# A fused two-block fp32 kernel: the loads, the row scaling and the first two weight panels of its opening phase are reordered

### What is the reference?

```python
meta = jnp.broadcast_to(meta_tokens[None], (B, N_META, D_MODEL))
h = jnp.concatenate([meta, x], axis=1)              # 16 + 256 rows of 2048
u = rms_norm(h, norm_mix_pre[i])                    # row scale, then a gain per column
...
u = h @ w_in + b_in                                 # conformer_conv: 2048 -> 4096
a, g = jnp.split(u, 2, axis=-1)
u = a * jax.nn.sigmoid(g)
u = depthwise_conv(u, w_dw) + b_dw; u = silu(layer_norm(u)); u = u @ w_out + b_out
h = h + rms_norm(u, norm_mix_post[i])
h = h + rms_norm(swiglu(rms_norm(h, norm_ffn_pre[i])), norm_ffn_post[i])
...
h = second_block(h[:, N_META:])                     # gated mixers, a 16-expert router, a last norm
```

### What was edited?

SyncE issues the two halves of `x`, then panels 0 and 1, then the taps, then panels 2 and 3 and the weights `wst`; the router's weights `wr` go behind the first four panels of the next product, on SyncE's queue instead of ScalarE's. The seven small vectors are issued by ScalarE. The meta rows' sum of squares moves from ScalarE to VectorE. The rows are scaled on VectorE in four chunks of 512 columns, the first two ahead of its loop and the others inside it, instead of whole halves on ScalarE and VectorE. Only the first tile of small vectors is turned at the start; the five tiles with the taps are turned after panel 1. TensorE multiplies a tile of ones by itself 20 times before it waits for the small vectors, and 10 times after each half of `x` has landed. Its loop does the transposes of step k and, from step 6 on, the products of step k-6 for panel 0; the last six steps of panel 0 alternate with the first six of panel 1, then come the low products of panel 0 and the rest of panel 1. ScalarE rounds panels 0 and 1 at its steps 4 and 10, instead of ahead of and behind its loop.

```diff
@@ -339,19 +343,21 @@
             for t in range(TOK):
                 sp.dma_start(h[:, t, :], x[0, t * P:(t + 1) * P, :]).then_inc(x_in[t], 16)
-            for src, at in ((norm_mix_pre, V_PRE), (conv_b_in, V_BIN), (conv_b_dw, V_BDW), (conv_ln_g, V_LG),
-                            (conv_ln_b, V_LB), (norm_ffn_pre, V_FPRE), (norm_mix_g_2, V_MIX2)):
-                r = src.rearrange("a (k p) -> (a k) p", p=P)
-                sp.dma_start(vst[at:at + r.shape[0], 0, :], r).then_inc(vec_in, 16)
+            w_in = conv_w_in[0]
+            def first_panel(s):
+                m, g = divmod(s, 2)
+                panel(0, s, columns(w_in, g * D + m * P), P, first=True)
+            first_panel(0)
+            first_panel(1)
             taps = conv_w_dw[0].rearrange("t (k p) -> (t k) p", p=P)
             for q in range(4):
                 r = min(P, TAPS * KT - q * P)
                 sp.dma_start(vst[0:r, 1 + q, :], taps[q * P:q * P + r, :]).then_inc(vec_in, 16)
             sp.dma_start(vst[0:3 * CT, 5, :], conv_w_2[0].rearrange("t (k p) -> (t k) p", p=P)).then_inc(vec_in, 16)
-            w_in = conv_w_in[0]
-            for s in range(4):
-                m, g = divmod(s, 2)
-                panel(0, s, columns(w_in, g * D + m * P), P, first=True)
+            first_panel(2)
+            first_panel(3)
+            sp.dma_start(wst, sgu_w_s_2[0].rearrange("h i j -> i h j")).then_inc(ws_in, 16)
             with sp.Fori(1, B // 4) as r:
                 n = r * 4
                 for s in range(4):
...
@@ -362,6 +368,9 @@
                     sp.dma_start(dst, columns(w_in, n * (P // 2) + (g * D + m * P))).then_inc(raw_in[slot], 16)
             for s in range(4):
                 panel(B, s, rows_of(conv_w_out[0], s * P), D)
+            sp.dma_start(wr[:, :, 0:GROUPS], w_router_group_2[0].rearrange("(k p) g -> p k g", p=P)).then_inc(wr_in, 16)
+            sp.dma_start(wr[:, :, GROUPS:GROUPS + EXPERTS],
+                         w_router_expert_2[0].rearrange("(k p) g -> p k g", p=P)).then_inc(wr_in, 16)
             with sp.Fori(1, (KT) // 4) as r:
                 j = r * 4
                 for s in range(4):
...
@@ -526,33 +535,30 @@
             a.dma_start(gB[0:META, :], meta_tokens).then_inc(meta_in, 16)
+            for src, at in ((norm_mix_pre, V_PRE), (conv_b_in, V_BIN), (conv_b_dw, V_BDW), (conv_ln_g, V_LG),
+                            (conv_ln_b, V_LB), (norm_ffn_pre, V_FPRE), (norm_mix_g_2, V_MIX2)):
+                r = src.rearrange("a (k p) -> (a k) p", p=P)
+                a.dma_start(vst[at:at + r.shape[0], 0, :], r).then_inc(vec_first, 16)
             a.wait_ge(var_ready, 3)
             warm(2)
-            a.wait_ge(x_in[0], 16)
-            squares(h[:, 0, :], 0)
-            a.wait_ge(meta_in, 16)
-            squares(gB[0:META, :], 2, META)
-            a.wait_ge(x_in[1], 16)
-            squares(h[:, 1, :], 1)
-            a.wait_ge(ssq_ready, 3)
+            for t in range(TOK):
+                a.wait_ge(x_in[t], 16)
+                squares(h[:, t, :], t)
+            a.wait_ge(ssq_ready, 2)
+            a.wait_ge(meta_sq, 2)
             root(st[:, SS:SS + 3], st[:, RT:RT + 3], 1.0 / D, st[:, EPS_AT:EPS_AT + 1])
-            a.wait_ge(scale_ready, 1)
-            fn(tmp[:, 0, :], h[:, 0, :], ACT.Copy, scale=st[:, RS:RS + 1]).then_inc(xn_ready, 1)
-            hi(0, 0)
-            a.dma_start(wst, sgu_w_s_2[0].rearrange("h i j -> i h j")).then_inc(ws_in, 16)
-            a.dma_start(wr[:, :, 0:GROUPS], w_router_group_2[0].rearrange("(k p) g -> p k g", p=P)).then_inc(wr_in, 16)
-            a.dma_start(wr[:, :, GROUPS:GROUPS + EXPERTS],
-                        w_router_expert_2[0].rearrange("(k p) g -> p k g", p=P)).then_inc(wr_in, 16)
             a.wait_ge(vec_ready, 1)
             for k in range(KT):
+                if k == 4:
+                    hi(0, 0)
+                if k == 10:
+                    hi(0, 1)
                 a.wait_ge(turned, k + 1)
                 fn(xTA[:, k, 0:TM], ps[:, k % 4, 0:TM], ACT.Copy,
                    scale=vcol[:, V_PRE + k:V_PRE + k + 1]).then_inc(xhi_ready, 1)
-            hi(0, 1)
             def a_group(g):
...
@@ -931,21 +937,38 @@
             V.memset(st[:, EPS_AT:EPS_AT + 1], RMS_EPS).then_inc(var_ready, 1)
             V.memset(st[:, LN_EPS_AT:LN_EPS_AT + 1], LN_EPS).then_inc(var_ready, 1)
+            v.wait_ge(var_ready, 1)
+            v.wait_ge(meta_in, 16)
+            V.tensor_tensor(tmp[0:META, 1, :], gB[0:META, :], gB[0:META, :], ALU.mult).then_inc(meta_sq, 1)
+            v.wait_ge(meta_sq, 1)
+            V.reduce_sum(st[0:META, SS + 2:SS + 3], tmp[0:META, 1, :], AX_X).then_inc(meta_sq, 1)
             v.wait_ge(vec_turned, 1)
-            V.tensor_copy(flat(vT[:, 0:4, :]), ps[:, 0, :])
-            V.tensor_copy(vT[:, 4, 0:TAPS * KT - 3 * P], ps[:, 1, 0:TAPS * KT - 3 * P])
-            V.tensor_copy(vT[:, 5, 0:3 * CT], ps[:, 1, P:P + 3 * CT]).then_inc(vec_ready, 1)
+            V.tensor_copy(vT[:, 0, :], ps[:, 7, 0:P]).then_inc(vec_ready, 1)
             v.wait_ge(root_ready, 1)
             V.reciprocal(st[:, RS:RS + 3], st[:, RT:RT + 3]).then_inc(scale_ready, 1)
             v.wait_ge(scale_ready, 1)
-            V.tensor_scalar(tmp[:, 1, :], h[:, 1, :], st[:, RS + 1:RS + 2], None, ALU.mult).then_inc(xn_ready, 1)
-            V.tensor_scalar(gB[0:META, :], gB[0:META, :], st[0:META, RS + 2:RS + 3], None, ALU.mult).then_inc(xn_ready, 1)
+            def scaled(c):
+                at = c * BANK
+                for t, done in enumerate((x0_ready, x1_ready)):
+                    V.tensor_scalar(tmp[:, t, at:at + BANK], h[:, t, at:at + BANK], st[:, RS + t:RS + t + 1],
+                                    None, ALU.mult).then_inc(done, 1)
+            V.tensor_scalar(gB[0:META, 0:BANK], gB[0:META, 0:BANK], st[0:META, RS + 2:RS + 3], None, ALU.mult).then_inc(xn_ready, 1)
+            scaled(0)
+            V.tensor_scalar(gB[0:META, BANK:D], gB[0:META, BANK:D], st[0:META, RS + 2:RS + 3], None, ALU.mult).then_inc(xn_ready, 1)
+            scaled(1)
             for k in range(KT):
+                if k in (4, 8):
+                    scaled(k // 4 + 1)
                 v.wait_ge(xhi_ready, k + 1)
                 V.scalar_tensor_tensor(out=xTA[:, k, TM:2 * TM], in0=ps[:, k % 4, 0:TM],
                                        scalar=vcol[:, V_PRE + k:V_PRE + k + 1], in1=xTA[:, k, 0:TM],
                                        op0=ALU.mult, op1=ALU.subtract).then_inc(xlo_ready, 1)
+            v.wait_ge(vec_turned, 2)
+            V.tensor_copy(flat(vT[:, 1:5, :])[:, 0:TAPS * KT], ps[:, 7, 0:TAPS * KT])
+            V.tensor_copy(vT[:, 5, 0:3 * CT], ps[:, 6, 0:3 * CT]).then_inc(vec_ready, 1)
             v.sem_inc(glu_done, 2)
             v.wait_ge(pad_ready, 1)
...
@@ -1543,34 +1566,75 @@
             pe.wait_ge(ident_ready, 1)
             pe.wait_ge(ones_ready, 2)
-            pe.wait_ge(vec_in, 16 * 12)
-            for r in range(6):
+            def keep_busy(count, bank):
+                for _ in range(count):
+                    mm(ps[:, bank, 0:P], ones[:, :], ones[:, :], start=True, stop=True)
+            keep_busy(20, 6)
+            pe.wait_ge(vec_first, 16 * 7)
+            tr(ps[:, 7, 0:P], vst[:, 0, :], ident[:, :]).then_inc(vec_turned, 1)
+            pe.wait_ge(x_in[0], 16)
+            keep_busy(10, 6)
+            pe.wait_ge(x_in[1], 16)
+            keep_busy(10, 6)
+            def hi_products(k, slot):
+                w = whi[:, slot, k * P:(k + 1) * P]
+                mm(ps[:, 4 + slot, 0:TM], w, xTA[:, k, 0:TM], start=(k == 0), stop=False)
+                mm(ps[:, 4 + slot, 0:TM], w, xTA[:, k, TM:2 * TM], start=False, stop=False)
+            def lo_products(slot):
+                pe.wait_ge(lo_pool, slot + 1)
+                for k in range(KT):
+                    i = mm(ps[:, 4 + slot, 0:TM], wlo[:, slot, k * P:(k + 1) * P], xTA[:, k, 0:TM],
+                           start=False, stop=(k == KT - 1))
+                i.then_inc(mm_done, 1)
+            pe.sem_inc(pe_taps, 2)
+            LAG = 6
+            pe.wait_ge(vec_ready, 1)
+            for k in range(KT):
+                if k >= 4:
+                    pe.wait_ge(xlo_ready, k - 3)
+                if k % 4 == 0:
+                    pe.wait_ge(xn_ready, 1 if k == 0 else 2)
+                    pe.wait_ge(x0_ready, k // 4 + 1)
+                    pe.wait_ge(x1_ready, k // 4 + 1)
+                b = ps[:, k % 4, :]
+                tr(b[:, 0:META], gB[0:META, k * P:(k + 1) * P], ident[0:META, 0:META])
+                for t in range(TOK):
+                    i = tr(b[:, META + t * P:META + (t + 1) * P], tmp[:, t, k * P:(k + 1) * P], ident[:, :])
+                i.then_inc(turned, 1)
+                if k == LAG:
+                    pe.wait_ge(hi_ready, 1)
+                if k >= LAG:
+                    hi_products(k - LAG, 0)
+            pe.wait_ge(hi_ready, 2)
+            for k in range(KT - LAG, KT):
```

(68 more changed lines are left out.)

### What did one profiled run look like?

How to read it: one execution, slowest core, us unless ns; L and a number is a source line. 1 busy time by engine, 2 the same in 40 slices (tenths; PEclk the granted TensorE clock), 3 DMA queues, 4 the chain that set the end, 5 groups by cost and what they waited for, 6 DMA issues and landing times.

```text
span 2421.3 us, 34706 instructions
## 1 busy us (share of the span) xinstructions
PE 2314.5 (96%) x12053; PEld 1970.3 (81%) x12053; DVE 1590.7 (66%) x1775; ACT 1278.2 (53%) x1246; POOL 174.3 (7%) x67
## 2 busy tenths in 40 slices
PE   6999897999999999997999999999979999999997
PEld 5999686888888878886888888887857777778775
DVE  1899676555555544445576654476458888888887
ACT  4444346555555544445443444544346676767775
POOL 3767000000000000000020000000000000000000
PEclk9999898999999999999999999999979999999998
DMA  7655255666667655555566666654519989999994
GB/s 178 170 158 156 78 182 152 188 189 191 191 181 194 186 166 191 191 191 191 154 184 186 171 191 191 191 174 167 194 58 341 354 304 369 323 342 355 314 369 185
DMA packets 494081, 510.86 MB, mean 211 GB/s; under 512 B 12205, under 2 KB 407109, under 8 KB 475077
## 3 DMA queue, kind: packets, MB, share of 16 engines
q1 hardware_dynamic: 487732, 503.68, 65.4%
q0 software_dynamic: 1104, 5.78, 0.7%
q10 hardware_dynamic: 5200, 0.82, 0.2%
HBM read 508.15 MB, written 2.10 MB: 211 GB/s over the span
## 4 chain that ended last, share of the span: by engine, by line
PE 87%; DVE 5%; ACT 3%; issue 2%; DMA 1%; SPq 0%; ACTq 0%; DVEq 0%
PE ps L1722 23%; PE ps L1662 17%; PE ps L1727 12%; PE ps L1855 8%; PE ps L1871 7%; PE ps L1859 4%; PE ps L1553 3%; PE ps L1554 3%; PE ps L1595 3%; ACT whi L513 2%; PE ps L1757 2%; DVE wlo L920 2%; DMA raw<-in_w_exp_up 1%; PE ps L1836 1%; DVE ps L978 1%
## 5 line engine op out<-in xcount | busy, mean ns | idle before, releaser
L920 DVE TENSOR_TENSOR wlo<-raw,whi 128x2048 fp32r<-128x2048 f32 x444 | 1017.5, 2292 | 337.3 <-ACT whi L513 335.9
L513 ACT ACTIVATE whi<-raw 128x2048 fp32r<-128x2048 f32 x476 | 911.6, 1916 | 533.7 <-PE ps L1662 220.4
L1722 PE MATMUL ps<-xT,whi 128*128 128x512 f32 x2688 | 647.4, 392 | 7.3 <-DVE xT L1255 3.8
L1722 PEld LDWEIGHTS ps<-xT,whi 128*128 128x128 f32 x2688 | 494.6, 189 | 103.5 <-issue 4.0
L1727 PEld LDWEIGHTS ps<-xT,wlo 128*128 128x128 f32 x2688 | 347.3, 191 | 15.6 <-DVE wlo L920 1.2
L1727 PE MATMUL ps<-xT,wlo 128*128 128x256 f32 x2688 | 351.8, 283 | 0.8 <-DVE wlo L920 0.8
L1662 PE MATMUL ps<-whi,act 128*128 128x512 f32 x1168 | 283.5, 396 | 3.2 <-ACT act L613 3.2
L1662 PEld LDWEIGHTS ps<-whi,act 128*128 128x128 f32 x1168 | 223.8, 192 | 52.7 <-ACT act L613 3.7
L1855 PE MATMUL ps<-whi,moe_r 128*128 128x512 f32 x1024 | 258.3, 394 | 6.0 <-ACT whi L513 6.0
L688 ACT ACTIVATE wk<-ps 128x256 f32<-128x256 f32 x184 | 68.8, 383 | 353.1 <-PE ps L1727 352.7
L1855 PEld LDWEIGHTS ps<-whi,moe_r 128*128 128x128 f32 x1024 | 191.5, 189 | 49.6 <-ACT whi L513 7.6
(11 more groups left out here) (253 smaller groups left out, 1707.5 us busy)
## 6 DMA issues: line engine op xcount, KB each, us to landing
raw<-in_w_in SPq DMA_DIRECT2D x72, 1024.0 KB, 5.5
raw<-in_w_exp_gate SPq DMA_DIRECT2D x64, 1024.0 KB, 5.4
raw<-in_w_exp_up SPq DMA_DIRECT2D x64, 1024.0 KB, 5.5
raw<-in_w_exp_down SPq DMA_DIRECT2D x64, 1024.0 KB, 4.9
raw<-in_ffn_w_gate SPq DMA_DIRECT2D x44, 1024.0 KB, 5.6
raw<-in_ffn_w_up SPq DMA_DIRECT2D x44, 1024.0 KB, 5.6
raw<-in_ffn_w_down SPq DMA_DIRECT2D x44, 1024.0 KB, 4.8
raw<-in_conv_w_in SPq DMA_DIRECT2D x32, 1024.0 KB, 6.3
```

The lines of the kernel that those rows point to most:

```text
L513: fn(whi[:, s % 2, :], raw[:, s % RING, :], ACT.Copy).then_inc(hi_ready, 1)
L920: V.tensor_tensor(wlo[:, s % 2, :], raw[:, s % RING, :], whi[:, s % 2, :], ALU.subtract).then_inc(lo_ready, 1)
L1722: mm(ps[:, bank, :], whi[:, s % 2, at:at + P], xT5[:, k0 + k, :], start=(k == 0), stop=False)
```

### How fast was the old version?

| what | value |
|---|---|
| time, median of 3 | 2423.39 us (2423.36 to 2424.99) |
| profiled execution, its own time | 2423.37 us |
| span of the profiled execution | 2421.3 us |
| granted TensorE clock, mean over the span | 0.976 |
| busy: PE, PEld, DVE, ACT, POOL | 96%, 81%, 66%, 53%, 7% |
| the chain that ended last, by engine | PE 87%, DVE 5%, ACT 3%, issue 2%, DMA 1% |
| first 40th of the span (0 to 60.5 us), busy tenths | PE 6, PEld 5, DVE 1, ACT 4, POOL 3, DMA 7 |

### What was expected?

The prediction took the first 52 us, without overlap, to set the shift of the TensorE-paced rest: 51.5 - 36 = 15.5 us less, taken as 14, giving 2409.4 us, range 2403 to 2419.

### What happened to the run time?

New time over old: 0.9969, so close to no change.

The change took the time from 2424.99 us to 2415.43 us (medians of 13 runs each, 2417.77 to 2430.57 and 2410.55 to 2420.87). The ratio is 0.9969 with a 95% interval of 0.9960 to 0.9978: 7.5 us less, between 5.3 and 9.7. (The two medians lie 9.6 us apart, which is inside that interval.) The span went from 2421.3 to 2413.2 us. The forecast of 2409.4 us had the direction; it wanted 14 us, and by the ratio there were about half as many.

What follows compares the result with a forecast made beforehand.

Steps and rivals of the forecast that it cites:

- it wanted 14 us: Whole kernel: 15.5 us less by the sum, taken as 14 for a partly lost clock or a late panel.
- the shift carries to the end: Behind panel 1's end at 51.55 us: later stages run on TensorE's pace, so the shift carries almost whole.
- TensorE's pace in the loop: Opening loop: if the ones-matmuls raised the clock, VectorE paces the 16 steps, which end near 25 us.
- VectorE's 0.50 us: Opening loop: VectorE's time per step, 16 x 0.50 = 8 us, taken as the pace at the raised clock.
- forecast 36 us: End of the opening: after 25 us, 9.5 us of high and low products and about 1.5 us of taps' turn.
- a possible loss of a part: TensorE may lose the higher clock for part of the loop; with a late panel, the reason for 14, not 15.5.
- the transposes near 13 us: Start of the loop: x's second half done near 11 us, scaled chunks follow, first transposes near 13 us.
- its own terms of 8 and 3 us: The sixteen steps: 8 us at VectorE's pace and about 3 us of scaling beside them.
- the forecast's counter-case: Opening: ones-matmuls at the lower clock hold TensorE until about 19 us, panel 1 ends near 50; 2430 us; slower 0.05.

### Why the prediction had the direction right and the size wrong

**Where the gain comes from.** The change starts TensorE's useful work sooner, and the whole kernel behind it moves up. The first product came at 19.88 us instead of 25.22, panel 2's first product at 43.87 us instead of 51.55, and the last rounding of the first product at 240.39 us instead of 248.04. The largest part that a run shows by itself is that ScalarE no longer issues the router's weights there, which held it for 7.73 us while the first transposed tile waited to be read. With only the router's and the spatial weights' loads moved in the kernel before, panel 1 ended at 47.90 us instead of 51.55 (3.65 us) in one trace and at 45.16 us in another, where the clock also rose early; with this part taken back out of the changed kernel, it ended 2.8 us later, at 45.23 instead of 42.42. So it is 2.8 to 3.65 of the 7.7 us, between a third and a half, and not nearly all. The rest comes from the other parts together, less the 1.45 us of the taps' late turn: the transposes no longer wait for ScalarE to scale half of the rows and round the first panel, and start at 15.4 instead of 18.7 us, and seven steps of them are done ahead of the first product instead of four. How that rest divides between the chunks and the order of the loop was not tried.

**That the shift carries to the end was right.** It was 7.7 us at panel 2, 7.65 us at the end of the first product and 8.1 us of span. That these agree so closely is in part luck. In nine traces of the two kernels and their variants, the stretch from that last rounding to the end took between 2171.2 and 2176.4 us (2173.3 before, 2172.8 in the changed kernel), with no order that follows the opening.

**The step that failed: TensorE's pace in the loop.** The forecast had the ones-matmuls raise the clock and the 16 steps run at VectorE's 0.50 us, ending near 25 us. The clock was up from the first transpose (0.38 us for two), and was lost at 20.0 us, until 33.6 us. In that stretch a step took 1.29 us. The last transposes ended at 31.8 us, 6.8 us behind the forecast, of which 2.4 us are the late start below. The cost of the lost clock can be sized from the traces: ten pairs of high products and nine sets of transposes took 12.4 us (from 19.88 to 32.24 us), and at the higher pace (0.25 and 0.53 us) would take 7.3; the 22 pairs and the two panels' low products behind them took 10.2 instead of 9.5. Together that is 5.8 us of the 7.9 us by which panel 2 missed its forecast 36 us; the late start is the rest. A run bears it out: with twelve ones-matmuls put between the first six steps of transposes, the clock stayed at 1.00 through the loop and panel 1 ended 2.8 us sooner, although the added matmuls are 12 x 0.22 = 2.7 us of work and TensorE idled 1.0 us for VectorE.

**Why the clock was lost.** The forecast named this as a possible loss of a part and gave it, together with a late panel, 1.5 us; it should have been in the sum. Between 15.4 and 19.9 us the changed kernel gave TensorE seven steps of transposes and then 0.8 us of nothing. Three runs filled this stretch with ordinary matmuls: one did the transposes as ordinary matmuls by the identity, one put ones-matmuls behind every step of the loop, and one put them behind its first six steps. All three kept the clock, and in the last of them the later steps, transposes and products in turn, kept it too. With the two loads given back to ScalarE, TensorE had four steps of transposes and then nothing, and the clock was lost again, at 19.1 us. The idle time alone does not explain it: the changed kernel kept the clock over 1.8 us of idle time between its two batches of ones-matmuls and over 0.85 us ahead of panel 2, and the run with twelve ones-matmuls kept it over 1.0 us in the middle of the loop. So in these traces a gap cost the clock only behind four or seven whole steps of transposes; whether the transposes would lose it with no gap behind them, no run shows. The Trainium skill's page TensorE: Matmul & The Clock Gate, in Part 4, PE-mode transpose, says that transposes don't count as TensorE's being busy as matmuls do; by that rule seven steps of them can't hold the higher clock, and the traces agree with it, but not with a wider reading, since in one trace the clock rose in the middle of a loop that alternates transposes and products.

**Ones-matmuls that buy nothing.** The forecast started the transposes near 13 us. The rows were ready at 13.42 us, but TensorE was held until 15.38 us by ones-matmuls, whose second half waited for the small vectors to land at 10.6 us. Without all forty of them, the first transpose came at 14.40 us at the lower clock and panel 2 began at 44.03 us, against 43.87, although x landed 0.8 us later in that trace. What they gave in pace they took in start, and the clock that they had raised was let go as the products began, where it is worth most.

**The engine that sets the step.** The forecast took VectorE's 0.50 us for a step once the clock is up. With the clock kept, a step of transposes and products took 0.78 us, 0.53 us and 0.25 us of TensorE's own work. So TensorE sets the step at either level. The forecast's 12 us for the sixteen steps (13 to 25 us; its own terms of 8 and 3 us give 11) was near all the same, by luck: at the higher clock they would be 7 x 0.53 + 0.8 + 7.3 = 11.8 us, for another reason than VectorE's scaling.

**What the forecast's counter-case said.** It had the ones-matmuls hold TensorE until 19 us at the lower clock. The first 20 took 6.8 us, with the pace doubling while they ran (9 matmul passes started between 2 and 4 us, 10 between 6 and 7 us), and the second 20 ran at the higher level (4.5 us), so they held it to 15.4 us. The time stayed clear of no change.

**How far single traces reach.** Two traces of one program, the kernel before with the two loads moved, differ by 2.7 us at the end of panel 1, by the moment of the clock's rise alone. That is as much as the 2.8 us by which the run with twelve ones-matmuls and the run with the loads given back differ from the changed kernel, and the changed kernel's loss of the clock was seen in one trace of it. What carries these readings is what the traces show beside the time: ScalarE's 6.15 us of issuing ahead of a first write that came 3.3 us later, and a clock that was kept in all three runs with the stretch filled, and lost in both traces in which it had been raised and the stretch was left as it was. In another execution each of these sizes can come out different by as much.

### What carries over to other kernels?

Warming TensorE's clock ahead of a stretch is worth something only if the stretch itself keeps it: look at what stands between the warm-up and the first dense products, and if it is transposes and a wait, try a few plain matmuls there. Here twelve there gained 2.8 us where forty in front gained nothing; the twelve without the forty were not tried. The issue of a DMA by a compute engine can hold that engine, here for 6.15 and 7.73 us (the router's expert weights, 128 KB in runs of 64 bytes); put it on a queue whose engine has nothing on the critical path. Small runs alone are not the reason: the router's group weights, as many runs of 16 bytes and issued just ahead, took 0.60 us. Why the second of the two holds its engine is open. In an opening, compute each engine's own time per step at both clock levels before naming the one that sets the pace.

### What did the runs show of the hardware beyond that?

VectorE's scaling of SBUF rows waits for GpSimd's subtraction. A pair of chunks takes 0.86 us when GpSimd is idle; the fourth pair, at 22.47 us while GpSimd subtracts from 19.91 to 24.46 us, took 2.67 us in the changed kernel, 2.61 us in the kernel with the loads moved back and 2.96 us with the twelve ones-matmuls. Only in the last did it reach TensorE, as the 1.0 us of idle time. VectorE's low parts of the activations, which it reads from PSUM and SBUF, took 0.50 us during the same subtraction as at other times. The page SBUF — State Buffer of the Trainium skill, SBUF: two separate sides, says that the two engines share one pair of ports, which VectorE needs for some of its instructions only, and that whoever starts first holds it for a whole instruction while the other waits; the traces agree, as each such pair ended 0.7 us behind the end of the subtraction.

Two traces of one program had the clock rise at 31.8 and near 40 us, which moved the end of panel 1 by 2.7 us. A difference of that size between two single traces of an opening proves nothing about an edit by itself. The page TensorE: Matmul & The Clock Gate of the Trainium skill, What's actually happening, also says that the moment of the rise varies from run to run; the traces agree.

One execution of the changed kernel ran its products at about half the pace of the lower level from start to end (0.43 us each instead of 0.23; two transposes took 0.69 to 0.85 us instead of 0.62) and took 8135 us, while the columns of the granted clock showed 1.00. What put the chip there is open.
